# Token blocks of 256, 256, 256 and 288 in place of thirds of 352 in the input projection and in branch B's projection

### What does this kernel compute?

```python
def project(x, g_in, w_in, w_alpha_up, b_alpha):
    xn = rmsnorm(x, g_in)                 # x (tokens, 1024)
    h = xn @ w_in                         # w_in (1024, 5648)
    dq, dk, dv, dg, gq, gk, gv, gg, ga, mg = split(h)
    log_a = log_sigmoid(ga @ w_alpha_up + b_alpha) / 16
...
# branch A: differential attention of dq, dk, dv, block-causal for the prompt,
#           against a cache of 256 keys for the sample tokens
# branch B: gated linear attention of gq, gk, gv with decays log_a, in chunks
def merge_branches(x, oa, ob, da_gate, gla_gate, merge_logits, ...):
    oa = rmsnorm(oa, da_norm_g) * (1 - lam_init) * silu(da_gate)     # 4 heads x 128
    ob = rmsnorm(ob, gla_norm_g) * silu(gla_gate)                    # 4 heads x 128
    g_a, g_b = split(sigmoid(merge_logits))
    mixed = g_a * (oa @ w_branch_a) + g_b * (ob @ w_branch_b)        # 512 -> 1024
    return x + mixed @ w_out                                         # 1024 -> 1024
```

### What was edited?

The tokens are cut into blocks of 256, 256, 256 and 288 columns wherever the input projection and branch B's projection went by thirds. Each of their weight tiles therefore has four units in place of three. x is transposed in groups of two, two, two and three row tiles, so a block needs only its own group. The opening list, the places of the recurrence's small stages among the units, and the number of branch B's units behind each of the last steps are laid anew; waits that counted thirds count blocks. Branch A's projection keeps its thirds, and the output projection is as it was.

```diff
@@ -22,6 +22,8 @@
 TT = SEQ // P
 NTT = TT + 1
 TH = T // 3
+BLOCKS = [(0, 256), (256, 512), (512, 768), (768, T)]
+NB = len(BLOCKS)
 H = 4
 DK, DV = 64, 128
 GDK, GDV = 64, 128
@@ -38,18 +40,20 @@
 O_GQ, O_GK, O_GV, O_GG = 2048, 2304, 2560, 3072
 O_GA, O_MG = 3584, 3600
 BIG = -1e30
-DRAIN = (2, 3, 3, 2)
+DRAIN = (3, 4, 4, 3)
 A_SPLITS = {0: 0, 1: 1, 3: 2, 6: 3, 8: 4, 10: 5, 11: 6, 13: 7, 15: 8, 17: 9, 19: 10}
 LATE = [("b", 0), ("b", 1), ("b", 2), ("b", 3), ("a", 0), ("a", 1), ("o", 0), ("o", 1), ("a", 2), ("o", 2), ("o", 3), ("o", 4),
         ("a", 3), ("o", 5), ("o", 6), ("o", 7)]
 STEPS = H * NTT
 COLS = {"ga": O_GA, "gk": O_GK, "gq": O_GQ, "gv": O_GV, "gg": O_GG, "mg": O_MG,
         "dq": O_DQ, "dk": O_DK, "dv": O_DV, "dg": O_DG}
-X_ORDER = """sq0 ms0 xn0 sq1 ms1 sq2 ms2 xn1 xn2 gain hi0 lo0 hi1 xt0,0 xt0,1 xt0,2 xt0,3 lo1 sq3 ms3 unit0,0,0
- xt0,4 xt0,5 xt0,6 xt0,7 sq4 xn3 ms4 sq5 ms5 unit0,0,1 unit1,0,0 xn4 sq6 xn5 ms6 sq7 unit1,0,1
- xt1,0 xt1,1 xt1,2 xt1,3 xn6 ms7 sq8 ms8 unit0,1,0 xt1,4 xt1,5 xt1,6 xt1,7 xn7 xn8 unit0,1,1 unit1,1,0
- xt2,0 xt2,1 xt2,2 xt2,3 unit1,1,1 xt2,4 xt2,5 xt2,6 xt2,7 unit0,2,0 unit0,2,1 split2 gr0 gr1 unit1,2,0 gr2 lam unit1,2,1"""
-XG = [range(3 * g, 3 * g + 3) for g in range(3)]
+X_ORDER = """sq0 ms0 xn0 sq1 ms1 xn1 sq2 ms2 gain hi0 lo0 xt0,0 xt0,1 xt0,2 xt0,3 hi1 sq3 xn2 ms3 unit0,0,0
+ xt0,4 xt0,5 xt0,6 xt0,7 lo1 xn3 sq4 ms4 unit0,0,1 xt1,0 xt1,1 xt1,2 xt1,3 sq5 xn4 ms5 unit1,0,0
+ xt1,4 xt1,5 xt1,6 xt1,7 sq6 xn5 ms6 unit1,0,1 unit0,1,0 unit0,1,1 xt2,0 xt2,1 xt2,2 xt2,3 sq7 xn6 ms7 unit1,1,0
+ xt2,4 xt2,5 xt2,6 xt2,7 sq8 xn7 ms8 xn8 unit1,1,1 unit0,2,0 unit0,2,1 xt3,0 xt3,1 xt3,2 xt3,3 unit1,2,0
+ xt3,4 xt3,5 xt3,6 xt3,7 unit1,2,1 unit0,3,0 unit0,3,1 split2 gr0 gr1 unit1,3,0 gr2 gr3 lam unit1,3,1"""
+XG = [range(0, 2), range(2, 4), range(4, 6), range(6, NTT)]
+RG = [range(3 * g, 3 * g + 3) for g in range(3)]
 G_KEPT = 2 * 2 * 8 * P + NTT * 2 * GDV + 2 * T + 2 * P + 2 * NLEV * 64 + 3 * 2 * P + 2 * T + NTT * 2 * P + 2 * P + (NLEV + 2) * P + NLEV * 64 + 4 * GDV
 REST = G_KEPT - (3 * T + KC + (NTT + 2) * DV + 3 * SEQ + 2 * TT * P + 3 * DV)
...
@@ -115,12 +119,22 @@
 
 def unit_no(t, th):
 
-    return 2 * th + t if t < 2 else 3 * t + th
+    return 2 * th + t if t < 2 else NB * t + th
 
 
 def units_done(t):
 
-    return unit_no(t, 2) + 1
+    return unit_no(t, NB - 1) + 1
+
+
+def span_of(n):
+
+    return slice(*BLOCKS[n])
+
+
+def block_width(n):
+
+    return BLOCKS[n][1] - BLOCKS[n][0]
 
 
...
@@ -153,13 +167,14 @@
         if t < len(tiles) - 1:
             stages.append(("unit", t, th, 0))
         else:
-            for n in ((0, 1), (), (2,))[th]:
+            for n in ((0, 1), (), (2, 3), ())[th]:
                 stages.append(("ulo", t, n))
                 stages.append(("bsplit", n))
         if later:
             stages.append(later.pop(0))
+        stages.extend(middle)
         stages.append(("unit", t, th, 1))
-        if th == 2:
+        if th == NB - 1:
             if kind in ("gg", "dg"):
                 stages.append(("silu", t))
             elif kind in ("gv", "dv", "dk"):
...
@@ -187,14 +202,11 @@
     for what in X_ORDER.split():
         name = what.rstrip("0123456789,")
         stages.append((name,) + tuple(int(v) for v in what[len(name):].split(",") if v))
-    for n, u in enumerate(part["first"][6:]):
+    early = {0: ("rank", 0), 1: ("rank", 1), 3: ("la",), 4: ("la2",), 6: ("la3",), 7: ("la4",), 8: ("gE", 0, 0), 10: ("gK", 0, 0)}
+    for n, u in enumerate(part["first"][2 * NB:]):
         unit(*u)
-        if n < 6:
-            stages.append((("rank", 0), ("rank", 1), ("la",), ("la2",), ("la3",), ("la4",))[n])
-        elif n == 6:
-            stages.append(("gE", 0, 0))
-        elif n == 7:
-            stages.append(("gK", 0, 0))
+        if n in early:
+            stages.append(early[n])
     for j in range(2):
         if j:
...
@@ -217,9 +229,7 @@
             if c + 1 < NTT:
                 stages.append(("gE", j, c + 1))
             for n, u in enumerate(fill[c]):
-                unit(*u)
-                if n == 0 and c + 1 < NTT:
-                    stages.append(("gK", j, c + 1))
+                unit(*u, [("gK", j, c + 1)] if n == 1 and c + 1 < NTT else ())
             if c:
                 stages.append(("gT", j, c - 1))
             stages.append(("gS", j, c))
...
@@ -617,16 +627,16 @@
             if kind == "in" and w >= 2 or kind == "b" and i < 2:
                 act_.wait_ge(s_unit, units_done(w - 2))
             elif kind == "b":
-                act_.wait_ge(s_bunit, 6 * (i - 1))
+                act_.wait_ge(s_bunit, 2 * NB * (i - 1))
             elif kind == "a" and i < 2:
-                act_.wait_ge(s_bunit, 6 * (i + 3))
+                act_.wait_ge(s_bunit, 2 * NB * (i + 3))
             elif kind == "a":
                 act_.wait_ge(s_aunit, 6 * (i - 1))
             elif kind == "o" and i == 0:
                 freed(act_, ("aO", H - 1, NTT - 1))
                 act_.wait_ge(s_tmst, 32 * 2 * H)
             elif kind == "o" and i == 4:
-                act_.wait_ge(s_bunit, 3 * KD_)
+                act_.wait_ge(s_bunit, NB * KD_)
             nc.scalar.activation(halves(w)[0], raw[w % 2][:, :, 0:P if w else RANK], ACT.Copy).then_inc(s_whi, 1)
 
...
@@ -840,8 +850,8 @@
                     t, th = st[1], st[2]
                     tk, i, _ = tiles[t]
                     u = unit_no(t, th)
-                    cols = slice(TH * th, TH * (th + 1))
-                    bank = PJ[u % 2][:, 0:TH]
+                    cols = span_of(th)
+                    bank = PJ[u % 2][:, 0:block_width(th)]
                     if th == 0 and t in ft_no and ft_no[t] >= NFT:
 
...
@@ -1308,11 +1318,11 @@
                                             ALU.subtract).then_inc(s_al, 1)
                 elif kind == "bunit":
                     f, th = st[1], st[2]
-                    u = 3 * f + th
-                    cols = slice(TH * th, TH * (th + 1))
+                    u = NB * f + th
+                    cols = span_of(th)
                     dve.wait_ge(s_bunit, u + 1)
                     dve.wait_ge(s_tld[f % 3], 16 * (f // 3 + 1))
-                    nc.vector.scalar_tensor_tensor(out=MB[:, f, cols], in0=gates[f % 3][:, cols], scalar=1.0, in1=PJ[u % 2][:, 0:TH],
+                    nc.vector.scalar_tensor_tensor(out=MB[:, f, cols], in0=gates[f % 3][:, cols], scalar=1.0, in1=PJ[u % 2][:, 0:block_width(th)],
                                                    op0=ALU.add, op1=ALU.mult).then_inc(s_bout, 1)
                 elif kind == "aunit":
...
@@ -1507,17 +1517,17 @@
                         last.then_inc(s_unit, 1)
                 elif kind == "bunit":
                     f, th = st[1], st[2]
-                    u = 3 * f + th
-                    cols = slice(TH * th, TH * (th + 1))
+                    u = NB * f + th
+                    cols = span_of(th)
                     w = NP_ + f // 2
                     pe.wait_ge(s_wlo, w + 1)
                     if u < 2:
-                        pe.wait_ge(s_uout, 3 * NP_)
+                        pe.wait_ge(s_uout, NB * NP_ - 1 + u)
                     else:
                         pe.wait_ge(s_bout, u - 1)
-                    pe.wait_ge(s_bl, min(u, 2) + 1)
+                    pe.wait_ge(s_bl, min(u, NB - 1) + 1)
                     for k in range(H):
-                        last = three(PJ[u % 2][:, 0:TH], halves(w)[0][:, H * (f % 2) + k, :], halves(w)[1][:, H * (f % 2) + k, :],
+                        last = three(PJ[u % 2][:, 0:block_width(th)], halves(w)[0][:, H * (f % 2) + k, :], halves(w)[1][:, H * (f % 2) + k, :],
                                      BHB[:, k, cols], BLB[:, k, cols], k == 0, k == H - 1)
                     last.then_inc(s_bunit, 1)
...
@@ -1543,9 +1553,9 @@
                         take()
                     elif st[1] == 0:
                         pe.wait_ge(s_wus, 1)
-                        pe.wait_ge(s_grh, 6)
-                        pe.wait_ge(s_grl, 3)
-                    for i in XG[st[1] if kind == "rank" else 2]:
+                        pe.wait_ge(s_grh, 2 * NB)
+                        pe.wait_ge(s_grl, NB)
+                    for i in RG[st[1] if kind == "rank" else 2]:
                         out = SC[:, i // 2, 2 * P * (i % 2):2 * P * (i % 2 + 1)] if i < TT else turn[0:DEC, 0:2 * P]
                         last = nc.tensor.matmul(out, g["GA"][:, tok(i)], g["WU"][:, :], start=True, stop=True)
                     if kind == "la":
```

More of the change, by code:

```diff
@@ L133, in whole @@
     def whole(kind, i):
-        for th in range(3):
+        for th in range(NB):
             unit(kind, i, th)
@@ L140, in flush, with unit @@
             stages.append(later.pop(0))
-    def unit(kind, i, th):
+    def unit(kind, i, th, middle=()):
         if kind == "b":
@@ L174, in unit @@
                     stages.append(("gate", 0))
-    part = {name: [(k, i, th) for k, i in v for th in range(3)] for name, v in phases().items()}
```

(17 more changed lines are left out.)

### What did one profiled run look like?

The page is one execution under the profiler, slowest core; times in us unless marked ns, Lnnn a source line. Parts: engine busy times, 40 slices in busy tenths (PEclk is TensorE's granted clock), DMA queues, the critical chain, the costliest instruction groups (busy, mean ns, idle before and its releaser), DMA issues.

```text
span 929.3 us, 16661 instructions
## 1 busy us (share of the span) xinstructions
PE 906.3 (98%) x6664; PEld 834.3 (90%) x6664; DVE 474.7 (51%) x1103; ACT 362.2 (39%) x879; POOL 117.0 (13%) x210
## 2 busy tenths in 40 slices
PE   5999999999999999999999999999999999999997
PEld 4799999989999999999899989988998999988885
DVE  6623477741217776244564455446538775751224
ACT  6655444431335454134443344334435333430011
POOL 2001133310002332000000000000000002530000
PEclk9999999999999999999999999999999999999999
DMA  8021013122110213151142201221114235741222
GB/s 280 14 59 46 24 52 89 47 75 73 46 46 24 79 31 94 53 196 30 41 140 75 76 1 47 75 75 47 48 47 156 77 94 162 213 152 46 91 91 79
DMA packets 85903, 74.11 MB, mean 80 GB/s; under 512 B 4730, under 2 KB 78148, under 8 KB 85572
## 3 DMA queue, kind: packets, MB, share of 16 engines
q1 hardware_dynamic: 85828, 73.06, 25.7%
HBM read 53.32 MB, written 19.73 MB: 79 GB/s over the span
## 4 chain that ended last, share of the span: by engine, by line
PE 92%; DMA 2%; DVE 2%; ACT 1%; issue 1%; POOL 1%; SPq 0%; DVEq 0%; POOLq 0%; ACTq 0%
PE proj_bank L1443 20%; PE proj_bank L1445 19%; PE proj_bank L1444 19%; PE turn_bank L1703 4%; PE score_banks L1443 4%; PE score_banks L1445 4%; PE score_banks L1444 4%; PE score_banks L1670 4%; PE turn_bank L1687 2%; DMA w_raw<-in_w_out 2%; PE turn_bank L1559 1%; PE turn_bank L1618 1%; PE score_banks L1603 1%; PE turn_bank L1621 1%; DVE branch_out L1296 1%
## 5 line engine op out<-in xcount | busy, mean ns | idle before, releaser
L1443 PE MATMUL proj_bank<-x_hi,w_hi 128*128 128x352 f32 x1032 | 342.7, 332 | 0.0
L1445 PE MATMUL proj_bank<-x_hi,w_lo 128*128 128x352 f32 x1032 | 332.2, 322 | 0.0
L1444 PE MATMUL proj_bank<-x_lo,w_hi 128*128 128x352 f32 x1032 | 331.3, 321 | 0.0
L1443 PEld LDWEIGHTS proj_bank<-x_hi,w_hi 128*128 128x128 f32 x1032 | 194.1, 188 | 2.2 <-issue 0.4
L1444 PEld LDWEIGHTS proj_bank<-x_lo,w_hi 128*128 128x128 f32 x1032 | 194.6, 189 | 0.0
L1445 PEld LDWEIGHTS proj_bank<-x_hi,w_lo 128*128 128x128 f32 x1032 | 193.8, 188 | 0.0
L634 DVE TENSOR_TENSOR w_lo<-w_raw,w_hi 128x1024 fp32r<-128x1024 f32 x49 | 59.9, 1222 | 65.0 <-ACT w_hi L630 65.0
L1002 ACT ACTIVATE probs<-score_banks,softmax_stats 128x128 f32<-128x128 f32 (+8 forms) x72 | 51.2, 713 | 77.3 <-DVE softmax_stats L1350 61.3
L1057 POOL TENSOR_TENSOR decays<-log_decay 128x128 f32<-128x128 f32 (+1 forms) x122 | 47.5, 423 | 151.2 <-ACT log_decay L939 151.2
L1072 POOL TENSOR_TENSOR stats<-stats,minus_half 128x1 f32<-128x1 f32 (+1 forms) x36 | 19.7, 547 | 367.3 <-DVE stats L1383 367.3
L1347 DVE TENSOR_REDUCE softmax_stats<-score_banks 128x1 f32<-128x128 f32 (+8 forms) x72 | 51.6, 717 | 18.5 <-PE score_banks L1674 18.3
(11 more groups left out here) (196 smaller groups left out, 1424.7 us busy)
## 6 DMA issues: line engine op xcount, KB each, us to landing
w_raw<-in_w_in SPq DMA_DIRECT2D x44, 512.0 KB, 4.6
merge_tanh_scratch<-feature_stage SPq DMA_DIRECT2D x16, 528.0 KB, 3.1
feature_stage<-merge_tanh_scratch SPq DMA_DIRECT2D x10, 528.0 KB, 3.6
x_rows<-in_x_prompt SPq DMA_DIRECT2D x8, 512.0 KB, 5.6
w_raw<-in_w_out SPq DMA_DIRECT2D x8, 512.0 KB, 5.0
branch_out<-in_x_prompt SPq DMA_DIRECT2D x8, 512.0 KB, 3.8
out<-branch_out SPq DMA_DIRECT2D x8, 512.0 KB, 2.6
tokens_stage<-merge_tanh_scratch SPq DMA_DIRECT2D x6, 528.0 KB, 3.7
```

Of the source, the lines that this page charges most:

```text
L1443: nc.tensor.matmul(out, wh, xh, start=first, stop=False)
L1444: nc.tensor.matmul(out, wh, xl, start=False, stop=False)
L1445: return nc.tensor.matmul(out, wl, xh, start=False, stop=last)
```

### How fast was the old version?

| | before |
|---|---|
| median of 3 runs | 930.18 us (929.95 to 930.64) |
| the profiled execution's own span | 929.3 us |
| TensorE busy | 906.3 us (98%) |
| VectorE, ScalarE, GpSimd busy | 474.7, 362.2, 117.0 us |
| waits of TensorE that the list of waits shows | norm_in_rows from DMA 7.8; turn_bank on branch_out (recurrence) 3.4; score_banks on x_rows 2.4; proj_bank on x_lo 1.1; score_banks on mixed_lo 0.8; issue 0.6; turn_bank on branch_out (attention) 0.4 us |
| 352-column projection matmuls | 3 x 1032, busy 322 to 332 ns each (they overlap: the next starts before one ends) |
| 128-column transposes in the steady part | mean 272 ns each (they overlap too) |
| 352-column matmuls of the first unit | start at 12.85, then 0.29 us apart from 13.29 to 15.04 us; from 19.01 us on 0.16 us apart |
| matmul pairs of tile 0's second part | 64 output rows; start at 28.45, 28.98, 29.50, 30.03 us; pairs of its last unit, from 38.58 us on, 0.32 us apart |
| the last unit of the opening list | starts its matmuls at 41.18 us, 24 of them |
| eviction of a 352-column unit by ScalarE | 460 ns |

### What was expected?

The prediction took TensorE to bound the kernel, busy 906.3 of 929.3 us. It summed 930.2 + 1.8 (steps) - 1.2 (earlier start) - 2.0 (denser opening) - 0.3 (waits) = 928.5 us, range 923.5 to 934.5 us.

### What happened to the run time?

The kernel now needs 1.9% more time.

The kernel takes 947.32 us (median of 4 runs, 946.54 to 951.5) against 930.34 us before in the same comparison: ratio 1.0193, 95% interval 1.018 to 1.0206. It is 17.0 us slower, where 1.7 us faster was forecast (928.5 against 930.2 us), and lies outside the range of 923.5 to 934.5 us. The profiled execution spans 946.2 us, 16.9 more than before.

The account below looks back on a forecast made before the run.

Parts of the forecast that it names:

- the price of a step: Input and branch B's projections: 256 columns take 116.8 ns, 288 take 131.3 ns; the four blocks add 1.8 us in all.
- the load, at 109 ns by twelve transposes: TensorE's weight load: 109 ns a step from twelve 128-column transposes, under 117 ns, so near but not the limit.
- The way to the other side: Load and stream don't overlap fully: 256-column steps take 120 ns, some 3,300 add 10 us, about 939 us; slower 0.25.
- the earlier first transpose: Opening: pairs of row tiles suffice, first transpose ready at 9.12 us instead of 10.37, about 1.2 us earlier.
- denser work behind it: Opening up to 45.0 us: finer groups with twice the independent unit work between them may return 2 us of thin pacing.
- The waits were to shrink by 0.3 us: Recurrence and attention stages: they should hold with shorter units, and their waits, 3 us in all, may shrink by 0.3 us.

Follow-up runs that it names:

- first bench: Kernel before plus an unused tail of matmuls, 128 to 512 columns wide, with 128 or 64 weight columns: 119.6 or 116.0 ns a step at 256.
- second bench: Kernel before plus the same unused tail, now 224 to 304 columns wide, with 128 or 64 weight columns: 118.8 or 115.6 ns a step at 256.

### Why was the prediction wrong?

**Main cause.** Cutting the tokens into four blocks of 256, 256, 256 and 288 columns made TensorE, which bounds the kernel, step longer in sum. A product of one weight slice over all tokens takes 488.3 ns in four steps (118.4 ns from one matmul's start to the next at 256 columns, 133.0 at 288) where it took 479.5 ns in three (159.8 at 352), and 1,128 of these make 9.9 us of the 17.0 us lost. In a tail of such matmuls behind the kernel, with no other engine at work, the four steps took 6.9 to 9.3 ns more than the three (two benches: 488.7 and 491.1 against 481.8 ns), so it is TensorE's own doing and no contention. With four blocks everywhere but in the opening the kernel took 948.62 us; with four blocks in the opening alone it took 930.08 us against 930.19 us before.

**Where it comes from.** Two things add up. Each matmul has a fixed part, so four cost more than three: 2.7 ns of the first bench's 9.3, measured with half as many weight columns (1.7 of 6.9 with the second bench's steps). And a matmul of 256 columns is hardly longer than the load of 128 weight columns that goes on beside it. Such a step took 110.8 ns even for 128 columns of stream and 112.5 ns for 240, while with 64 weight columns 128 columns of stream took 60.0 ns. At 256 columns it took 119.6 ns with the large load and 116.0 with the small one (118.8 and 115.6 in the second bench): 110.8 and 116.0 ns side by side are not hidden one behind the other. The Trainium skill, page "TensorE: Matmul & The Clock Gate", section "Back-to-back issue gap", says that the spacing in a real kernel is set by the matmul and the weight load together; by this the traces here agree. The same section gives an isolated gap of N/2.4 + 2.5 ns, by which 352 columns would take an estimated 149 ns; the trace has 159.8, and the measurement decides.

**The step of the sum that failed: the price of a step.** The prediction drew a straight line through 160.0 ns at 352 columns and 232.0 ns at 512, read 1.7 ns of fixed cost from it, and carried it down to 116.8 ns at 256 and 131.3 ns at 288. It held that the load, at 109 ns by twelve transposes, stays hidden behind a stream of 117 ns. The kernel measured 118.4 and 133.0 ns. 1.6 or 1.7 ns a step look like nothing, but four of them stand against the small difference that was to be priced: 1.8 us forecast, 9.9 us measured. A difference of two nearly equal sums was extrapolated from outside the range of widths, towards the place where the weight load begins to show.

**The way to the other side was named, and it is what happened.** The prediction gave it as load and stream at 109 and 117 ns that don't overlap fully, a step of 120 ns, and 939 us, and set the chance of slower at 0.25. The kernel has 118.4 ns, and the benches 118.8 to 119.6 ns. The chance was too low: 109 against 117 leaves 7% of margin. And the trace of before held the very step, in the small product for the gate rank: 256 columns, 128 weight columns, though 96 rows. The timeline of TensorE in the kernel before:

```profile
48.87 0.53 PE L1550 MATMUL score_banks<-w_alpha_stacked,gate_rank_stacked 96*128 96x256 f32 x3
49.23 0.32 PE L1443 MATMUL proj_bank<-x_hi,w_hi 128*128 128x352 f32 x1
...
53.10 0.52 PE L1550 MATMUL score_banks<-w_alpha_stacked,gate_rank_stacked 96*128 96x256 f32 x3
53.45 0.33 PE L1443 MATMUL proj_bank<-x_hi,w_hi 128*128 128x352 f32 x1
```

Three steps in 0.36 and in 0.35 us are 120 and 117 ns each, where the line had said 116.8. This way put the steps at 10 us above the line's 1.8, and 8.1 were measured. Its 939 us was too low even so, because it kept the gains forecast for the opening and had nothing for longer waits.

**The opening: an earlier start, and little gained.** Forecast were 3.2 us: 1.2 from the earlier first transpose, 2.0 from denser work behind it. With the opening alone changed the kernel came out at a ratio of 0.9998 (0.9986 to 1.001). The first x transpose did come 1.8 us earlier with the whole change (8.58 us against 10.37). But the next pair of row tiles is ready no sooner: TensorE waits 1.35 us for VectorE's normalizing at 16.95 us, since ScalarE waits for the load of row tile 3 and starts on it only at 11.90 us, and VectorE splits a weight tile before it turns to it. While TensorE waits, at about 16.6 us, the granted clock falls to its lower level of 1.2 GHz. The timeline and the windows of TensorE of the whole change (length, TensorE busy and matmuls, granted clock, DMA share, GB/s):

```profile
8.58 1.97 PE L1479 MATMUL score_banks<-ident,x_rows 128*128 128x128 f32 x8 [0.88 <-DVE x_rows L1139]
...
16.95 1.97 PE L1479 MATMUL score_banks<-ident,x_rows 128*128 128x128 f32 x8 [1.35 <-DVE x_rows L1139]
```

```profile
14.00:16.00 2.00, 1.60 (x8) 1.00 1.04 399
16.00:18.00 2.00, 1.05 (x5) 0.65 0.50 124
18.00:20.00 2.00, 2.00 (x11) 0.50 0.92 249
20.00:22.00 2.00, 2.00 (x19) 1.00 1.10 299
```

Before, the clock doesn't fall there. By the end of the opening list 0.23 us of the lead is left (44.80 against 45.03 us). What the fall costs can be read from four traces that share this opening, wait of 1.34 or 1.35 us included. In two the clock fell, and the first matmul behind the opening list started at 44.80 us (the whole change) and 45.12 us (the opening alone). In two it stayed at 1.00, and that matmul started at 43.77 us (branch B's projection back at thirds) and 43.54 us (even blocks of 264 columns behind the opening). So the finer opening is worth 1.3 to 1.5 us where the clock holds, under half of the forecast, and the fall takes about 1.3 us of that back. The forecast had no term for the clock in it, and why it holds in one execution and falls in another stays open, since each of the four kernels has one trace. The Trainium skill, page "TensorE: Matmul & The Clock Gate", Part 1, tells of a gate between the same two levels that follows how busy TensorE has been; the two falls beside an idle stretch of 1.34 and 1.35 us agree with it, and the two kernels that kept 1.00 through the same wait show that the wait alone doesn't decide.

**The waits were to shrink by 0.3 us and grew by 3.4.** The forecast held that the recurrence and attention stages cover their small steps with shorter units as well. Two things show. The recurrence puts projection units between its dependent steps, and with four units a tile 24 of them fall on nine chunks as 3, 3 and 2 in place of an even 2. A chunk with only two units has 6.0 us of projection work where it had 7.7. In two such chunks TensorE waits for the update of the state; the timeline of TensorE in the whole change has there

```profile
165.15 0.70 PE L1628 MATMUL turn_bank<-state,q_decayed 128*128 128x256 f32 x2 [0.82 <-DVE branch_out L1306]
```

where before no such wait was over 0.2 us; in sum 4.5 us in place of 3.4. The other chunks with two units wait 0.2 us as before, so the short work alone doesn't explain the two. And single waits came up, as if stages followed their units too soon (argued, not tested). They are: on log_alpha_lo 0.9, on the eviction of gla_k 0.4, on da_out 2.0 (0.4 on branch_out before), and 1.5 us of issue in place of 0.6 in branch B's units shortly before branch A's projection. In return a wait of 0.8 us on mixed_lo went.

**The account.** Behind the opening list the profiled execution is 16.7 us longer. Steps make 9.7 of it (1,104 products of 8.8 ns, without those of the opening) and waits 4.2. Some 2 us more belong to those waits: in twelve places, ten of them in the list, TensorE waits between a unit and the next work, where before it waited in none, and the list counts idle time from the last matmul's end, 0.28 us behind its start, though the next one could have started 0.12 us behind it. Under 1 us stays open. No run restored the even spacing of units in the recurrence, so the waits are read from the traces and their causes not tested.

### What carries over to other kernels?

Where TensorE bounds a kernel, price a change of width by steps of that width with that number of weight columns, and not by a line through longer ones; the trace at hand may hold such a step in a small product. A few ns a step, over thousands of steps, outweigh what a finer opening can give. Keep the stream well longer than the weight load beside it; here 256 columns over 128 weight columns still paid some 3 ns a step. An earlier first matmul is worth only what the next input and the clock allow, and work laid evenly between dependent steps should stay even when the pieces change in number.

### What did the runs show of the hardware?

- The step of such float32r matmuls with 128 weight columns stays between 110.8 and 112.5 ns up to 240 columns (110.8 at 128, 112.1 at 192, 111.5 at 224, 112.5 at 240) and rises from there: 118.4 to 119.6 at 256, 132.3 at 288, 160.6 at 352, 231.9 at 512.
- Half the weight columns free the narrow steps: 60.0 ns at 128 columns, 89.0 at 192, 107.9 at 240.
- Beside an idle gap of 1.34 or 1.35 us, behind a stretch of short gaps and thin work, the granted clock fell to 0.50 in two kernels; in one of them, from about 16.6 to 20.0 us, the 256-column steps were 0.21 to 0.22 us apart in place of 0.12. Two other kernels with the same opening and the same gap kept 1.00. The fall cost about 1.3 us by the start of the first matmul behind the opening. Ten runs of the kernel with the opening alone changed took 928.5 to 930.1 us with a mean granted clock of 0.997 to 1.0, and 930.5 to 933.0 us with 0.994 to 0.996.
